# Hybrid encoder layer on eight cores: x tiles 4 to 7 asked for behind w_ada, q/k/v columns of w_in loaded apart, four groups of transposes ahead of the modulation

## The edit

SyncE asks for x tiles 4 to 6 only after the last of the four w_ada transfers has come, for tile 7 after the first tile is scaled, for 8 to 11 after the shuffle of round 0 and for 12 to 15 after the shuffle of round 3. GpSimd's queue loads the columns of w_in for k, for each half of q and for v by themselves. The four fills of group 0 have four PSUM banks and are transposed before the modulation; the k projection waits for hT channel block by channel block. In group 0, ScalarE and VectorE take the rope work in another order: `act_x` of group 1 behind the squares of rounds 0 and 1, `act_x` of group 2 behind all else of group 0.

```diff
+        def t_bank(nt, f):
+            return (0, 1, 4, 5)[f] if nt == 0 else f % 2
...
@@ sp_program
             e.dma_start(out=row_t.ap(), in_=frow).then_inc(d_row, 16)
+            e.wait_ge(d_wada[3], 16)
             for tb in range(4, NXT):
                 e.dma_start(out=xt[tb], in_=x_v[tb]).then_inc(d_xt[tb], 16)
+            e.wait_ge(s_xn, 1)
+            e.dma_start(out=xt[0], in_=x_v[NXT]).then_inc(d_xt[0], 16)
             e.wait_ge(d_row, 16)
             for nt in range(4):
-                for tb in (range(NXT, 15), range(15, 16), (), ())[nt]:
+                sp_shuffle(e, 3 * nt, nt)
+                for tb in (range(8, 12), range(12, 16), (), ())[nt]:
                     e.wait_ge(s_xn, tb - NXT + 1)
                     e.dma_start(out=xt[tb % NXT], in_=x_v[tb]).then_inc(d_xt[tb % NXT], 16)
-                for r in range(3 * nt, 3 * nt + 3):
-                    sp_shuffle(e, r, nt)
+                sp_shuffle(e, 3 * nt + 1, nt)
+                sp_shuffle(e, 3 * nt + 2, nt)
...
@@ pool_program
-            e.dma_start(out=Wqkv[:, :, 0:640], in_=win_v[:, :, 0:640]).then_inc(d_wqk, 16)
+            e.dma_start(out=Wqkv[:, :, 0:128], in_=win_v[:, :, 0:128]).then_inc(d_wk, 16)
+            for i in range(2):
+                e.dma_start(out=Wqkv[:, :, 128 + 256 * i:384 + 256 * i], in_=win_v[:, :, 128 + 256 * i:384 + 256 * i]).then_inc(d_wq[i], 16)
             e.dma_start(out=Wqkv[:, :, 640:896], in_=win_v[:, :, 640:896]).then_inc(d_wv, 16)
...
@@ pe_program
-            pe_transpose(e, 0, (0, 1))
+            pe_transpose(e, 0, (0, 1, 2, 3))
             e.wait_ge(s_cact, 4)
...
-            pe_transpose(e, 0, (2, 3))
             e.wait_ge(s_frow, 1)
             for nt in range(4):
                 r = 3 * nt
                 pe_rope_proj(e, r, nt)
-                if nt < 3:
+                if 1 <= nt < 3:
                     pe_transpose(e, nt + 1, (0, 1))
                 pe_rope_proj(e, r + 1, nt)
                 pe_rope_sum(e, r)
-                if nt < 3:
+                if 1 <= nt < 3:
                     pe_transpose(e, nt + 1, (2, 3))
+                if nt == 0:
+                    pe_transpose(e, 1, (0, 1))
                 pe_rope_proj(e, r + 2, nt)
+                if nt == 0:
+                    pe_transpose(e, 1, (2, 3))
                 pe_rope_sum(e, r + 1)
...
@@ pe_rope_proj
             if r == 0:
-                e.wait_ge(d_wqk, 16)
-            if r % 3 == 0:
-                e.wait_ge(s_hT, 8 * (nt + 1))
+                e.wait_ge(d_wk, 16)
+            if r in (1, 2):
+                e.wait_ge(d_wq[r - 1], 16)
...
                 for kc in range(KC):
+                    if r % 3 == 0:
+                        e.wait_ge(s_hT, 8 * nt + kc + 1)
...
@@ act_program
             act_x(e, 0, (0, 1, 2, 3))
+            act_rope_sq(e, 0)
+            act_rope_sq(e, 1)
             act_x(e, 1, (0, 1, 2, 3))
-            for nt in range(4):
+            act_rope_rq(e, 0)
+            act_rope_sq(e, 2)
+            act_rope_rq(e, 1)
+            act_v(e, 0)
+            act_v(e, 1)
+            act_rope_rq(e, 2)
+            act_x(e, 2, (0, 1, 2, 3))
+            for nt in range(1, 4):
...
                 act_rope_rq(e, r)
-                if nt < 2:
-                    act_x(e, nt + 2, (0, 1))
+                if nt == 1:
+                    act_x(e, 3, (0, 1))
                 act_rope_sq(e, r + 2)
                 act_rope_rq(e, r + 1)
                 act_v(e, 2 * nt)
-                if nt < 2:
-                    act_x(e, nt + 2, (2, 3))
+                if nt == 1:
+                    act_x(e, 3, (2, 3))
...
@@ dve_program
             dve_hT(e, 0, (0, 1, 2, 3))
+            dve_rope_t(e, 0, 0)
+            dve_rope_t(e, 1, 0)
             dve_xn(e, 1)
-            for nt in range(4):
+            dve_rope_out(e, 0)
+            dve_hT(e, 1, (0, 1))
+            dve_rope_t(e, 2, 0)
+            dve_hT(e, 1, (2, 3))
+            dve_rope_out(e, 1)
+            dve_rope_out(e, 2)
+            dve_xn(e, 2)
+            for nt in range(1, 4):
...
-                if nt < 2:
-                    dve_xn(e, nt + 2)
+                if nt == 1:
+                    dve_xn(e, 3)
                 dve_rope_out(e, r + 2)
```

More of the change, by code:

```diff
@@ L225, in build_program @@
         d_xt = [sem(f"d_xt{i}") for i in range(NXT)]
-        d_wqk, d_wv = sem("d_wqk"), sem("d_wv")
+        d_wk, d_wv = sem("d_wk"), sem("d_wv")
+        d_wq = [sem(f"d_wq{i}") for i in range(2)]
         d_slot = [sem(f"d_slot{i}") for i in range(12)]
@@ L504, in pe_transpose @@
             for f in fills:
-                tps = bank_bf(f % 2).rearrange("p (k t) -> p k t", k=2)
-                if 4 * nt + f >= 2:
+                tps = bank_bf(t_bank(nt, f)).rearrange("p (k t) -> p k t", k=2)
+                if nt >= 1:
                     e.wait_ge(s_hT, 2 * (4 * nt + f - 1))
@@ L901, in dve_hT @@
             for f in fills:
-                src = bank_bf(f % 2).rearrange("p (k t) -> p k t", k=2)
+                src = bank_bf(t_bank(nt, f)).rearrange("p (k t) -> p k t", k=2)
                 e.wait_ge(s_T, 4 * nt + f + 1)
```

## The program it belongs to

```python
c_act = silu(c)
shift, scale, gate = split(c_act @ w_ada + b_ada)              # w_ada: 1024 x 3072
h = rms_norm(x, g_pre) * (1 + scale) + shift                   # x: 2048 x 1024 a core
qa, ka, va, ga, qb, kb, vb, gb = split(h @ w_in)               # w_in: 1024 x 2560
qa, ka = axial_rope(rms_norm(qa)), axial_rope(rms_norm(ka))    # 8 and 2 heads of 64
oa = global_attention(qa, ka, va) * silu(ga)
ob = window_attention(qb, kb, vb, rel_table, sink) * silu(gb)  # +-128 keys
out = x + gate * rms_norm(concat(oa, ob) @ w_out, g_post)
```

## Where the time went without the edit

| | before |
|---|---|
| median of 3 runs (lowest, highest) | 632.23 us (630.83, 633.16) |
| the profiled execution: its time, span of its slowest core | 631.7 us, 630.2 us |
| spans of the eight cores | 623.2 to 630.2 us |
| busy share: PE, ACT, DVE, POOL | 76%, 66%, 59%, 24% |
| granted TensorE clock, mean of a core | 0.955 to 0.966 |
| ACT busy in 130:540 us / in 50:130 us | 331.3 us / 31.0 us |
| DVE busy in 130:540 us / in 50:130 us | 240.2 us / 60.5 us |
| square of a tile of x (ACT, 128x1024), mean | 1.053 us |
| exponent of the global scores (ACT, 128x1024), x256 | 247.1 us, 1.020 us each |

### Its profile

The page is one execution under the profiler, slowest core; times in us unless marked ns, Lnnn a source line. Parts: engine busy times, 40 slices in busy tenths (PEclk is TensorE's granted clock), DMA queues, the critical chain, the costliest instruction groups (busy, mean ns, idle before and its releaser), DMA issues.

```text
span 630.2 us, 10513 instructions; the slowest of 8 cores (623.2 to 630.2 us)
## 1 busy us (share of the span) xinstructions
PE 477.3 (76%) x2968; PEld 192.2 (30%) x3014; DVE 372.6 (59%) x728; ACT 418.0 (66%) x736; POOL 151.5 (24%) x94
## 2 busy tenths in 40 slices
PE   0302987979358988898898888898898189787995
PEld 0101444534113333233333333333333023233442
DVE  1604789761015666666686676676665257665766
ACT  2120445333258999999999999999989178953442
POOL 6400343356001131221411311313123111420000
PEclk9999988889779999999999999999999689999998
DMA  7999922128911112121321122221243921278886
GB/s 167 170 242 194 211 47 59 26 60 157 176 36 26 27 25 51 27 47 30 44 50 27 29 48 27 44 34 27 50 61 59 153 32 27 33 110 267 291 291 244
DMA packets 87187, 58.69 MB, mean 93 GB/s; under 512 B 66858, under 2 KB 78890, under 8 KB 87132
## 3 DMA queue, kind: packets, MB, share of 16 engines
q1 hardware_dynamic: 63996, 44.29, 27.4%
q0 software_dynamic: 23136, 13.73, 17.8%
HBM read 48.12 MB, written 10.50 MB: 93 GB/s over the span
## 4 chain that ended last, share of the span: by engine, by line
PE 44%; DMA 16%; DVE 13%; ACT 11%; issue 9%; SPq 4%; POOL 1%; DVEq 0%; POOLq 0%; ACTq 0%
PE psum L634 10%; ACT big L783 9%; DMA big<-w_ada 8%; PE psum L586 7%; PE psum L600 7%; PE psum L686 7%; PE psum L602 5%; DMA big<-big 4%; PE psum L532 3%; SPq L374 2%; PE psum L662 2%; DMA big<-scr 2%; DVE big L999 2%; DVE big L898 2%; DMA big<-b_gate 2%
## 5 line engine op out<-in xcount | busy, mean ns | idle before, releaser
L783 ACT ACTIVATE big<-psum 128x1024 bf16<-128x1024 f32 x256 | 247.1, 1020 | 8.4 <-PE psum L587 7.3
L439 POOL TENSOR_TENSOR big<-big 128x1536 bf16<-128x1536 f32 (+1 forms) x32 | 84.4, 2639 | 266.2 <-DVE big L1013 266.2
L999 DVE CUSTOM_DVE_ANT_0 big<-psum,big 128x384 f32<-128x384 f32 (+1 forms) x128 | 75.9, 593 | 80.9 <-PE psum L662 61.6
L586 PE MATMUL psum<-big 64*128 64x512 bf16 x256 | 84.7, 383 | 37.7 <-ACT big L783 35.8
L600 PE MATMUL psum<-big 128*64 128x512 bf16 x256 | 101.1, 395 | 5.2 <-DVE big L945 4.3
L601 PE MATMUL psum<-big 128*64 128x512 bf16 x256 | 101.6, 397 | 0.0
L797 ACT ACTIVATE big<-big 128x384 f32<-128x384 f32 (+1 forms) x128 | 77.4, 605 | 32.7 <-DVE big L999 32.1
L603 PE MATMUL psum<-big 128*64 128x512 bf16 x256 | 98.5, 385 | 0.0
L602 PE MATMUL psum<-big 128*64 128x512 bf16 x256 | 98.5, 385 | 0.0
L634 PE MATMUL psum<-big 128*128 128x512 bf16 x321 | 85.9, 386 | 5.0 <-issue 4.3
L587 PE MATMUL psum<-big 64*128 64x512 bf16 x256 | 86.0, 388 | 0.0
(11 more groups left out here) (110 smaller groups left out, 667.4 us busy)
## 6 DMA issues: line engine op xcount, KB each, us to landing
big<-x SPq DMA_DIRECT2D x32, 512.0 KB, 7.3
out<-big SPq DMA_DIRECT2D x16, 512.0 KB, 4.8
big<-w_ada POOLq DMA_DIRECT2D x6, 1024.0 KB, 22.8
big<-w_in POOLq DMA_DIRECT2D x13, 256.0 KB, 26.6
big<-big SPq DMA_DIRECT2D x80, 32.0 KB, 1.9
scr<-row SPq DMA_DIRECT2D x1, 2048.0 KB
big<-w_out POOLq DMA_DIRECT2D x8, 256.0 KB, 9.5
big<-scr SPq DMA_DIRECT2D x1, 1536.0 KB, 12.7
```

The source lines that it names most:

```text
L439: e.tensor_tensor(out=P4[hb][:, :, jsl], in0=s4[hb][:, :, jsl], in1=den[:, i0:i0 + 4].unsqueeze(2).broadcast_to([128, 4, 128 * (c1 - c0)]) ...
L586: e.matmul(bank(sL), QKA[lo, 4, ksl], QKA[lo, hp, qsl], start=True, stop=True)
L783: e.activation(out=PT[i % 4], in_=psum[:, sL:sL + 2, :], func=AF.Exp, scale=0.125).then_inc(s_exp, 1)
L999: e.tensor_tensor_reduce(out=s4[hb][:, h % 4, jsl], in0=bank(7)[:, 0:128 * (c1 - c0)], in1=BT[:, h, jsl], scale=-0.125, scalar=nsink[:, h: ...
```

## Forecast, written ahead of the run

Loading was taken to bound the kernel first, up to the modulation, then a chain through VectorE, ScalarE and SyncE's list. The sum was 632.2 + 2 (group 0) + 10 (group 1) = 644 us, range 636 to 651.

## Timing with the edit

Run time went up by 1.5%.

The changed kernel takes 642.24 us (median of 4 runs, 640.63 to 642.54), the one before 631.89 us in the same comparison: ratio 1.0154, 95% interval 1.0134 to 1.0174. In the profiled executions the slowest core's span went from 630.2 to 640.6 us; the cores lie between 627.5 and 640.6 us, 13 us apart, where they were 7 us apart. In some executions of any of these kernels the cores of one die, or of both, run some per cent longer at a lower granted clock: the ratios leave such executions out, the medians of the experiments do not.

What follows compares the result with a forecast made beforehand.

Steps and rivals of the forecast that it cites:

- 10 us for tiles of x that come late in group 1: Group 1, round 5's products: wait for tiles 12 and 13, asked for behind round 3's shuffle; 10.7 us, taken as +10.
- 2 us lost in group 0: Group 0: later x tiles and squares use up the gain from w_ada's earlier landing, with 2 us more.
- landing 4.2: Wait before round 5's products: the late tiles' landing after the request takes at least 4.2 us.
- second tile 1.6: Wait before round 5's products: the second late tile, 0.5 MB, adds 1.6 us.
- ScalarE's list, which holds round 5 behind two tiles: Group 1: ScalarE's list has squares of tiles 12 and 13 ahead of round 5's, so its products wait 10.7 us.
- Its first half: Group 0's start: with 3.5 MB of x moved ahead of the last w_ada no longer, w_ada lands about 11 us sooner.
- Both reasons that it gave for the loss: Group 0: x tiles 4 to 7 land near 57 us; their squares stand behind round 1's, four of 1.05 us.
- the sum for group 2's scaling: End of group 0: scaling of group 2, at 81.87 us before, was estimated to start near 84 us.
- reaches the end unshortened: From the modulation on, a VectorE, ScalarE and SyncE chain sets the pace; global attention waits for it, so shifts pass whole.

## Looking back

### Why the prediction was right

It forecast 644 us, 12 us more, from two terms: 10 us for tiles of x that come late in group 1, and 2 us lost in group 0. Measured were 642.24 us, 1.54% or 9.7 us more, and within the intervals the runs give all of it to the first term. So the direction and the main mechanism were right. That the number lies within 2 us is in part luck: the mean core became only 7.3 us longer, and what makes it 10.4 on the slowest is a wider spread between the cores, for which the prediction had no term.

**The cause.** Tiles 12 to 15 of x are asked for only behind the shuffle of round 3, while ScalarE squares two of them ahead of round 5 and VectorE scales all four right behind it. Put alone into the kernel before, these late requests give 643.0 us (ratio 1.0142, 1.0107 to 1.0176); taken alone out of the changed kernel, they leave 633.83 us (ratio 1.0003, 0.9964 to 1.0042). The whole change measured 1.0154. This is shown in both directions. Alone they are worth 1.42%, 9.0 us.

**Right in mechanism: the 10 us for late tiles.** The prediction added shuffle issue 2.4, request 0.3, landing 4.2, second tile 1.6, two squares 2.1, together 10.7 us (the terms make 10.6). On the slowest core the gap between round 3's output and round 5's products was 13.2 us: the shuffle's issue 2.4, 0.2 between the steps instead of 0.3 for the request, 5.3 from the request to the first tile's square instead of a landing of 4.2, the second tile's 3.1 later instead of 1.6, then 2.2 for the two squares. The landing had been taken from the smallest of the kernel before, as a least value, and the second tile from the queue's mean price a MB; both were too small here. Over the eight cores the gap grew by 11.4 us on the mean (from 1.6 to 13.0, output's start to products' start).

**Wrong in what the wait hangs from.** The prediction put the loss down to ScalarE's list, which holds round 5 behind two tiles. With all four squares moved behind round 5 the kernel still took 642.13 us: round 5 then started at 97.8 us (99.3 in the kernel before), and scaling of group 3 waited until 112.2 us, against 103.1 before (means of the cores). The requests themselves are late, and the list only chooses where one sees it.

**Wrong by 4 us: group 0.** The prediction had w_ada land 11 us sooner, since tiles 4 to 10 of x now come behind it, and then this whole head start eaten and 2 us more. Its first half held: the modulation came 10.8 us sooner (43.1 against 53.9, means) and round 0's products 17 us sooner. Both reasons that it gave for the loss held: the tiles of group 1 come late, and their squares stand behind those of round 1. With the squares moved ahead of them, and the late requests out, they waited for tiles that landed until about 57 us, and scaling came only 0.7 us sooner. So the next group's scaling, which before filled the wait for w_in, starts no sooner (59.5 against 58.8 us), TensorE waits 7.3 us for it with round 2's projection listed behind (slowest core), and of 17 us ahead at rounds 0 and 1 only 6.6 are left at round 2 and 2.0 at round 3. But 2.0 are left, not minus 2. The step that failed is the sum for group 2's scaling: it was put near 84 us and starts at 82.1 us on the mean (81.1 before), and the outputs of rounds 1 and 2, of which one stood behind it before, are already done and GpSimd is idle, so that it takes 2.74 us instead of 4.16 and the next round follows at once. With the late requests taken out 2.1 us are still there at attention's start (156.5 against 158.6 us) and don't show in the time (1.0003, plus or minus 0.4%).

**Wrong: "reaches the end unshortened".** The prediction passed a shift in this stretch on to the end whole. Of 10.4 us at round 5, 7.5 reach attention, on the mean; from there to the end all kernels need the same 468 to 469 us (the one with late requests alone 466.6). Part of what is given back is TensorE's clock: round 7's projection took 5.3 us for 16 matmuls before (4.3 to 6.0 over the cores), where TensorE had just waited for scaling, and takes 3.61 now. The slowest core is 10.4 us longer and the mean core 7.3, so the cores lie further apart: all eight ask for 2 MB each within a few microseconds, and round 5 starts between 106.3 and 111.8 us, where before it was 98.2 to 100.3. The core that starts it last is the slowest and the one that starts it first the fastest; that their requests hold each other up was not tested.

**What the head start hangs from.** With tiles 4 to 6 no longer held behind w_ada (and the late requests out), modulation comes 6.1 us later and attention 6.6 us later (four cores), and the kernel takes 636.19 instead of 633.83 us; by the ratios to the kernel before (1.0078 and 1.0003) that is 4.7 us. So holding them pays within the new order. Squares of x moved up between the rounds gained nothing (attention 158.1 against 156.5 us), because they then waited for tiles that land at 57 and from 73 us on, and held up the work behind them. Which order of requests would let the rest of the head start through was not tried.

### What to carry to other kernels

A queue that both waits for results and prefetches turns each prefetch behind such a wait into a dependency: place a request by the wait in front of it, and compare the time when the data is first wanted with that wait plus issue plus landing. A head start is worth what it leaves at the next thing that didn't move; here 17 us at round 0 became 6.6 us at round 2, as soon as the next group's x was needed, and 2 us at round 3. When a wait on a late transfer is taken off one engine's list, look for the next user of the same data before expecting anything back.

### What the runs showed of the hardware

TensorE's granted clock cost and gave a few microseconds on this path. Four stretches of the kernel after, slowest core (us, busy time of PE, PEld, DVE, ACT and POOL, granted clock, DMA share, GB/s):

```profile
95.00:100.00 5.00, 3.04 (x22) 1.96 (x20) 3.61 (x6) 0.00 (x0) 2.49 (x2) 1.00 0.02 5
...
105.00:110.00 5.00, 0.00 (x0) 0.00 (x0) 0.00 (x0) 1.61 (x3) 0.00 (x0) 0.50 0.98 280
110.00:115.00 5.00, 1.56 (x8) 1.14 (x9) 3.23 (x5) 4.82 (x9) 0.36 (x1) 0.50 0.10 39
...
120.00:125.00 5.00, 5.00 (x36) 2.66 (x35) 4.90 (x8) 0.60 (x1) 1.14 (x1) 1.00 0.17 46
```
and the timeline of the same core, TensorE:
```profile
96.13 1.91 PE L569 MATMUL psum<-big 128*128 128x256 bf16 x16
113.44 3.57 PE L569 MATMUL psum<-big 128*128 128x256 bf16 x16 [15.40 <-ACT big L790]
```

After 15.4 us idle the clock is at 0.50, its level of 1.2 GHz, and 16 matmuls of the same form take 3.57 instead of 1.91 us; from 120 us on, with TensorE busy again, it is at 1.00. The Trainium skill ("TensorE: Matmul & The Clock Gate", "Part 1: The HAM clock gate") says that the throttled level is the default and that activity lifts it; these rows agree.

With eight cores asking for 2 MB each within a few microseconds, core 3 of the kernel after moved 330 GB/s in 100 to 105 us, with a DMA share of 0.91, and the slowest core 280 GB/s in 105 to 110 us; there the first tile was squared 5.3 us after its request, where the shortest landing in the kernel before was 4.2 us. The Trainium skill ("DMA: Bandwidth & Descriptors", "Measured (HBM→SBUF, 128 partitions, SWDGE, issued from GpSimd)") gives about 358 GB/s for a core when both cores of a memory's pair stream; both rates lie under it, and no run here shows what one core gets with the others silent.

VectorE's scaling of four tiles (f32 in SBUF) took 4.16 us in the kernel before, from 81.87 us on, while GpSimd worked, and 2.74 us in the kernel after, from 82.75 us on, while GpSimd was idle until 87.92 us. GpSimd in the kernel before, slowest core:

```profile
80.37 2.12 POOL L427 TENSOR_TENSOR big<-big 128x512 f32<-128x512 f32 x1 [3.52 <-DVE big L928]
82.45 1.71 POOL L428 TENSOR_TENSOR big<-big 128x512 f32<-128x512 f32 x1
```

The same two instructions took 1.27 and 1.26 us at 74.36 and 75.58 us, with no scaling beside them. These rows show that both engines take longer together, not why.
